# The experts' down product: its second half from one full-precision product to three fp32r products

## The chip, the cores and the metric

The kernel runs on one core of one Trainium2 chip. The metric is the time of one execution on the device in microseconds (us), the median of several runs. The engines are named as the profile names them: PE is TensorE's matmuls and PEld its weight loads, DVE is VectorE, ACT is ScalarE, POOL is GpSimd and SP is SyncE, which here only issues DMAs.

## What is computed

One layer of a decoder step on 2048 prompt tokens and 32 sample tokens, 1024 wide, all in f32: two mixers, an output projection, then a mixture of experts and a final norm. The change lies in the experts. Of them the reference says, cut to what matters:

```
idx, wts = hier_route(h2, w_rg, b_rg, w_re, b_re)      # 2 of 32 experts for each of 2080 tokens
def one_group(args):                                    # xg: 128 rows of one expert
    xg, e = args
    return (jax.nn.silu(xg @ w_gate[e]) * (xg @ w_up[e])) @ w_down[e]
y_sorted = yb[dest] * wts.reshape(-1)[order][:, None]
return jax.ops.segment_sum(y_sorted, tok_sorted, num_segments=n)
```

`w_gate[e]` and `w_up[e]` are 1024 x 256, `w_down[e]` is 256 x 1024.

## The kernel before

The mixers and the routing take the first 1380 us or so and are not touched. Then `experts` (line 1968) works through blocks of 128 rows that share an expert; in the profiled execution there are 50 blocks. A block b passes five steps on PE, and PE's loop `step` (line 2445) has them for different blocks in a fixed order: `gate_up(b)`, `turn(b + 1)`, `out(b - 1)`, `turn_h(b)`.

- `gate_up(b)`: 8 slices of 128 rows of the joined gate and up weights (512 columns), each as three fp32r products. A factor is split in a high part (its value rounded to fp32r) and a low part (the rest), and `three` (line 157) adds high x high, low x high and high x low in PSUM. That is 24 matmuls of 512 columns.
- `turn(b + 1)` (line 2409): 8 transposes turn the next block's gathered rows into two PSUM banks.
- `out(b - 1)`, the down product (line 2433): the 256 hidden columns are two halves of 128. For each of the two output banks the first half is done by `three`, and the second by one plain f32 matmul (line 2442) whose factors are `hidden_T_rest` and the raw weights in `expert_down`.
- `turn_h(b)` (line 2430): 2 transposes of the block's hidden rows.

ACT and DVE prepare the factors, also in a fixed order for each block. ACT's `step`: `silu(b)` (the tanh, line 2202, which waits for `gate_up(b)`), `turned(b + 1)` (the high part of the turned rows, line 2185), one half of the high part of the gate and up weights of block b + 2 (line 2198), `weigh(b - 1)` (the output times the route's weight, line 2224), `hidden(b)` (lines 2208 and 2209), `down_high(b)` (line 2216, 128 x 1024), the other half of the weights (line 2198), and `records(b + 1)`, a small DMA. DVE's `step`: `silu(b)` (lines 2318 and 2321), `turned(b + 1)` (the low part of the turned rows, line 2304), two halves of the low part of gate and up weights (line 2313, one for block b + 1, one for b + 2), `hidden_low(b)` (line 2330) and `down_low(b)` (line 2326, 128 x 1024).

Which slot of the weight ring a block uses is known only at run time, so the engines read it from a table in SBUF by `listed`, a load into a register of the engine's sequencer; ACT has three such loads between `turned` and the first half of the weights (one for the DMA `tokens`, two for `weights`). `out(b)` on PE waits for `d_lo` (from `down_low(b)`), `hT_lo` (from `hidden_low(b)`) and `y_out`. `gate_up(b + 1)` waits for `xT_lo` (from `turned(b + 1)` on DVE) and for `w_lo`. The turned rows `xT` have two pairs of buffers, for even and odd blocks.

Of the kernel before, what the change touches and what calls it, by code (L numbers as in the profile page):

```python
# [1967 lines left out]
def experts(nc, a, s, kept, sb, sem, ps, ring, downs, listing, ready, outs):  # L1968
# [4 lines left out]
    xT = [[sb(f"gathered_T{n}_{part}", [P, KD, P], F32R) for part in ("hi", "lo")] for n in range(2)]  # L1973
# [3 lines left out]
    hT = [sb(f"hidden_T_{part}", [P, P], F32R) for part in ("hi", "lo")]  # L1977
    hT_rest = sb("hidden_T_rest", [P, P])
    wd = [sb(f"down_{part}", [P, D], F32R) for part in ("hi", "lo")]
# [190 lines left out]
    def on_scalar(act):  # L2170
# [8 lines left out]
        def turned(b, slot, more=True):  # L2179
            par = slot % 2  # L2180
            act.wait_ge(x_turned, b + 1)
            if not isinstance(b, int) or b > 1:
                act.wait_ge(gu, b - 1)
            for n in range(2):
                last = nc.scalar.copy(xT[par][0][:, 4 * n:4 * n + 4, :], ps[n][:, :].rearrange("p (k m) -> p k m", m=P))
            last.then_inc(xT_hi, 1)
            if more:
                tokens(b + 4, slot)

        def weights(b, par, parts=(0, 1)):  # L2190
            slot = listed(act, 0, b)
            if 0 in parts:
                need = listed(act, 1, b)
                act.wait_ge(w_ready, need)
                if not isinstance(b, int) or b > 1:
                    act.wait_ge(gu, b - 1)
            for n in parts:
                nc.scalar.copy(wg[par][0][:, n * HG:(n + 1) * HG], ring[:, bass.ds(slot * GU + n * HG, HG)]).then_inc(w_hi, 1)  # L2198

# [4 lines left out]
        def hidden(b, par):  # L2204
# [3 lines left out]
            nc.scalar.activation(hT[0][:, :], ps[4][:, 0:P], ACT.Copy, scale=0.5)  # L2208
            nc.scalar.activation(hT_rest[:, :], ps[4][:, P:2 * P], ACT.Copy, scale=0.5).then_inc(hT_ready, 1)

        def down_high(b):
# [4 lines left out]
            nc.scalar.copy(wd[0][:, :], downs[:, bass.ds(slot * DOWN, D)]).then_inc(d_hi, 1)  # L2216
# [29 lines left out]
        def step(b, slot, landed, before):  # L2246
# [3 lines left out]
            weights(b + 2, par, (0,))  # L2250
# [3 lines left out]
            weights(b + 2, par, (1,))  # L2254
# [45 lines left out]
    def on_vector(dve):  # L2300
        def turned(b, par):
            dve.wait_ge(xT_hi, b + 1)
            for n in range(2):
                last = nc.vector.tensor_tensor(xT[par][1][:, 4 * n:4 * n + 4, :], ps[n][:, :].rearrange("p (k m) -> p k m", m=P),  # L2304
                                               xT[par][0][:, 4 * n:4 * n + 4, :].bitcast(F32), ALU.subtract)
# [17 lines left out]
        def down_low(b):  # L2323
            slot = listed(dve, 0, b)
            dve.wait_ge(d_hi, b + 1)
            nc.vector.tensor_tensor(wd[1][:, :], downs[:, bass.ds(slot * DOWN, D)], wd[0][:, :].bitcast(F32), ALU.subtract).then_inc(d_lo, 1)

        def hidden_low(b):
            dve.wait_ge(hT_ready, b + 1)
            nc.vector.scalar_tensor_tensor(out=hT[1][:, :], in0=ps[4][:, 0:P], scalar=0.5, in1=hT[0][:, :].bitcast(F32),  # L2330
                                           op0=ALU.mult, op1=ALU.subtract).then_inc(hT_lo, 1)

        def step(b, par):
            silu(b, par)
            turned(b + 1, 1 - par)
# [9 lines left out]
        turned(0, 0)  # L2345
        weights(1, 1)
        silu(0, 0)
        turned(1, 1)
# [16 lines left out]
        turned(b + 1, 1)  # L2365
# [34 lines left out]
    def on_tensor(pe):  # L2400
# [11 lines left out]
        def gate_up(b, par):  # L2412
# [4 lines left out]
            for k in range(KD):  # L2417
# [3 lines left out]
                last = three(nc.tensor, ps[2 + par][:, :], (xT[par][0][:, k, :], xT[par][1][:, k, :]),  # L2421
# [11 lines left out]
        def out(b, par):  # L2433
            slot = listed(pe, 0, b)
# [163 lines left out]
```

## Time and profile before

| | |
|---|---|
| median of 3 runs | 1967.78 us (1967.21 to 1970.19) |
| profiled execution, its own time | 1968.77 us |
| span of its trace | 1967.1 us, 1.67 us less than its own time |
| PE busy | 1878.7 us, 96% of the span |
| DVE busy | 1139.2 us, 58% |
| ACT busy | 793.0 us, 40% |
| experts' blocks, from the first gathered rows turned to the last down product | 1384.9 to about 1884.8 us |
| granted TensorE clock, mean of the span | 0.972 |

The span runs from the first to the last instruction. A busy share is a mean over stages with different limits; a matmul's busy time overlaps that of the next, so pitches (start to start) are read from the timeline, not from mean durations. An idle time in square brackets behind a row is that of the engine just before it, with what ended it.

### The profile page before, as it was taken

Reading aid. Unit: us, or ns where it says so; the run is one execution under the profiler, and the core shown is the slowest. Engines: PE = TensorE matmul, PEld = TensorE weight load, DVE = VectorE, ACT = ScalarE, POOL = GpSimd, SP = SyncE. Lnnn points to the kernel's source line nnn. Section 1 sums busy time; section 2 is a strip of 40 time slices with the busy share of each in tenths; the row PEclk is TensorE's granted clock in tenths of the full one; section 3 lists DMA queues with packets and bytes.
Section 4 is the critical chain, followed back from the end, with each engine's and each line's share of the span. In section 5 each row is a group of like instructions: output and inputs, shape, how many; then the busy total and the mean of one; then the engine's idle time right before and its main releaser. Section 6 shows DMA issues by size and latency. Waiting matters only on the chain.

```text
span 1967.1 us, 30340 instructions
## 1 busy us (share of the span) xinstructions
PE 1878.7 (96%) x9317; PEld 1432.8 (73%) x9318; DVE 1139.2 (58%) x1995; ACT 793.0 (40%) x1427; POOL 250.9 (13%) x336
## 2 busy tenths in 40 slices
PE   5999999999899999999899999995999999999987
PEld 2788778877567777777688888884677777777732
DVE  3777777777530000003555555556688888888748
ACT  3445445544320010003111211122577777777722
POOL 0111011101000000000111101111122222222211
PEclk7999999999899999999999999997999999999989
DMA  9212222222574445546534444435888645789987
GB/s 379 97 77 109 108 77 88 109 108 82 190 249 171 181 175 194 194 174 248 211 136 147 149 142 146 149 107 182 301 305 301 223 141 185 270 300 361 326 299 324
DMA packets 175594, 379.56 MB, mean 193 GB/s; under 512 B 32236, under 2 KB 104092, under 8 KB 168352
## 3 DMA queue, kind: packets, MB, share of 16 engines
q1 hardware_dynamic: 137520, 318.05, 44.8%
q0 software_dynamic: 20560, 52.32, 7.0%
q10 hardware_dynamic: 17472, 8.66, 1.5%
q8 instruction: 22, 0.36, 0.1%
q14 instruction: 20, 0.16, 0.0%
HBM read 293.58 MB, written 103.73 MB: 202 GB/s over the span
## 4 chain that ended last, share of the span: by engine, by line
PE 64%; DVE 4%; DMA 2%; issue 1%; ACT 1%; ACTq 1%; SPq 0%; DVEq 0%; POOL 0%; POOLq 0%
PE fin L160 17%; PE fin L162 17%; PE fin L161 17%; PE fin L2442 4%; PE fin L2409 2%; PE fin L1764 2%; PE fin L1803 1%; PE fin L1256 1%; PE fin L2454 1%; DVE expert_gate_up L2385 1%; DVE expert_gate_up L2389 1%; ACTq L2025 1%; DMA w_out_raw<-in_w_o 1%; DVE expert_down L2378 1%; DMA w_gate_raw<-in_w_in 1%
## 5 line engine op out<-in xcount | busy, mean ns | idle before, releaser
L2313 DVE TENSOR_TENSOR gate_up_lo<-expert_gate_up,gate_up_hi 128x2048 fp32r<-128x2048 f32 x98 | 223.7, 2287 | 12.5 <-ACT gate_up_hi L2198 12.0
L2198 ACT CAST gate_up_hi<-expert_gate_up 128x2048 fp32r x98 | 188.3, 1923 | 87.9 <-issue 84.6
L160 PE MATMUL mix<-w_mix_hi,hT_hi 128*128 128x512 f32 (+3 forms) x544 | 203.7, 375 | 3.8 <-DVE hT_lo L601 2.5
L1166 DVE SCALAR_TENSOR_TENSOR ma_rows<-tanh_rows,fin 128x512 f32<-128x512 f32 x32 | 20.6, 683 | 310.2 <-PE fin L162 159.8
L161 PE MATMUL mix<-w_mix_hi,hT_lo 128*128 128x512 f32 (+3 forms) x544 | 199.3, 366 | 0.0
L162 PE MATMUL mix<-w_mix_lo,hT_hi 128*128 128x512 f32 (+3 forms) x544 | 198.8, 365 | 0.0
L160 PE MATMUL fin<-gate_up_hi,gathered_T_hi 128*128 128x512 f32 x400 | 160.4, 401 | 3.0 <-DVE gathered_T_lo L2304 1.6
L162 PE MATMUL fin<-gate_up_lo,gathered_T_hi 128*128 128x512 f32 x400 | 156.3, 391 | 0.0
L161 PE MATMUL fin<-gate_up_hi,gathered_T_lo 128*128 128x512 f32 x400 | 155.6, 389 | 0.0
L160 PEld LDWEIGHTS mix<-w_mix_hi,hT_hi 128*128 128x128 f32 (+1 forms) x544 | 100.9, 185 | 37.1 <-issue 20.3
L162 PEld LDWEIGHTS mix<-w_mix_lo,hT_hi 128*128 128x128 f32 (+1 forms) x544 | 100.9, 186 | 19.2
L161 PEld LDWEIGHTS mix<-w_mix_hi,hT_lo 128*128 128x128 f32 (+1 forms) x544 | 101.1, 186 | 16.4
L2132 POOL DMA_INDIRECT weighted_rows<-y_block,row_records x50 | 61.8, 1236 | 365.6 <-ACT y_block L2224 343.4
L160 PE MATMUL fin<-w_gate_hi,h_parts_b 128*128 128x512 f32 x256 | 103.1, 403 | 5.5 <-issue 4.5
L160 PE MATMUL fin<-w_gate_hi,h_parts 128*128 128x512 f32 x256 | 103.1, 403 | 0.6 <-DVE w_gate_lo L1145 0.6
L2442 PE MATMUL fin<-expert_down,hidden_T_rest 128*128 x200 | 103.6, 600 | 0.0
L160 PE MATMUL fin<-w_out_hi,merged_T_hi 128*128 128x512 f32 x256 | 101.1, 395 | 2.4 <-issue 2.4
L162 PE MATMUL fin<-w_gate_lo,h_parts_b 128*128 128x512 f32 x256 | 100.8, 394 | 0.0
L161 PE MATMUL fin<-w_gate_hi,h_parts_b 128*128 128x512 f32 x256 | 100.7, 393 | 0.0
L160 PE MATMUL fin<-w_out_hi,mixer_parts 128*128 128x512 f32 x256 | 100.5, 393 | 0.0
L161 PE MATMUL fin<-w_gate_hi,h_parts 128*128 128x512 f32 x256 | 100.5, 393 | 0.0
L162 PE MATMUL fin<-w_gate_lo,h_parts 128*128 128x512 f32 x256 | 100.1, 391 | 0.0
(359 smaller groups left out, 3980.5 us busy)
## 6 DMA issues: line engine op xcount, KB each, us to landing
expert_gate_up<-in_w_gate SPq DMA_DIRECT2D x32, 1024.0 KB, 7.5
expert_gate_up<-in_w_up SPq DMA_DIRECT2D x32, 1024.0 KB, 11.6
expert_down<-in_w_down SPq DMA_DIRECT2D x32, 1024.0 KB, 12.4
h_parts<-hT_split SPq DMA_DIRECT2D x16, 1024.0 KB, 5.1
mixer_parts<-oT_split SPq DMA_DIRECT2D x32, 512.0 KB, 8.2
w_ada_part<-in_w_ada SPq DMA_DIRECT2D x16, 1024.0 KB, 10.6
h_parts_b<-hT_split SPq DMA_DIRECT2D x16, 1024.0 KB, 4.9
expert_down<-weighted_rows SPq DMA_DIRECT2D x12, 1024.0 KB, 8.4
```

What stands on the lines that cost most here:

```text
L160: nc_mm(out, left[0], right[0], start=first, stop=False)
L161: nc_mm(out, left[1], right[0], start=False, stop=False)
L162: return nc_mm(out, left[0], right[1], start=False, stop=last)
L1166: last = nc.vector.scalar_tensor_tensor(out=ma[:, par, at], in0=tg[:, at], scalar=1.0, in1=ps[2 + n][:, :], op0=ALU.add, op1=ALU.mult)
L1256: done = nc.tensor.matmul(ps[6 + half][32 * j:32 * j + R, :], c_now[half][:, :], wc[half][:, j, :], start=first, stop=last, tile_position= ...
L1764: last = nc.tensor.transpose(ps[bank + k // 4][:, (k % 4) * P:(k % 4 + 1) * P], src[:, k * P:(k + 1) * P], ident[:, :])
L1803: last = nc.tensor.matmul(ps[5][rows, 0:m], wr[:, j * KD // 2 + k, :], h2T[:, at], start=(k == 0), stop=(k == KD // 2 - 1), tile_position= ...
L2132: pool.indirect_dma_start(out=s["y2"], out_offset=bass.IndirectOffsetOnAxis(ap=rec[:, slot, 0:1].bitcast(U32), axis=0), in_=y[:, half(slot ...
L2198: nc.scalar.copy(wg[par][0][:, n * HG:(n + 1) * HG], ring[:, bass.ds(slot * GU + n * HG, HG)]).then_inc(w_hi, 1)
L2313: nc.vector.tensor_tensor(wg[par][1][:, at], ring[:, bass.ds(slot * GU + n * HG, HG)], wg[par][0][:, at].bitcast(F32), ALU.subtract).then_ ...
L2409: last = nc.tensor.transpose(ps[k // 4][:, (k % 4) * P:(k % 4 + 1) * P], xg[:, par, k * P:(k + 1) * P], ident[:, :])
L2442: last = nc.tensor.matmul(ps[5 + n][:, :], hT_rest[:, :], downs[:, bass.ds(slot * DOWN + D + n * 512, 512)], start=False, stop=True)
```

## The change

The second half of the down product is done like the first: for each bank six fp32r matmuls stand where three and one f32 matmul stood. So that both halves have a high and a low part:

- `hidden_T_rest` is gone; `hT` is 256 wide, and ACT writes its high part in one instruction instead of two, DVE its low part in one that is 256 wide instead of 128.
- `wd` is 2048 wide instead of 1024: `down_high` on ACT and `down_low` on DVE each stay one instruction, twice as wide.
- `xT`, the turned rows, has one pair of buffers instead of two, so ACT's `turned(b)` waits for `gu` to reach b instead of b - 1.
- ACT's second `weights` call takes the slot that the first has read, so one load from the table is gone; PE's `out` reads no slot, so another is gone.

```diff
-    xT = [[sb(f"gathered_T{n}_{part}", [P, KD, P], F32R) for part in ("hi", "lo")] for n in range(2)]
+    xT = [sb(f"gathered_T_{part}", [P, KD, P], F32R) for part in ("hi", "lo")]
...
-    hT = [sb(f"hidden_T_{part}", [P, P], F32R) for part in ("hi", "lo")]
-    hT_rest = sb("hidden_T_rest", [P, P])
-    wd = [sb(f"down_{part}", [P, D], F32R) for part in ("hi", "lo")]
+    hT = [sb(f"hidden_T_{part}", [P, 2 * P], F32R) for part in ("hi", "lo")]
+    wd = [sb(f"down_{part}", [P, DOWN], F32R) for part in ("hi", "lo")]
...
             act.wait_ge(x_turned, b + 1)
-            if not isinstance(b, int) or b > 1:
-                act.wait_ge(gu, b - 1)
+            if not isinstance(b, int) or b > 0:
+                act.wait_ge(gu, b)
...
-            nc.scalar.activation(hT[0][:, :], ps[4][:, 0:P], ACT.Copy, scale=0.5)
-            nc.scalar.activation(hT_rest[:, :], ps[4][:, P:2 * P], ACT.Copy, scale=0.5).then_inc(hT_ready, 1)
+            nc.scalar.activation(hT[0][:, :], ps[4][:, 0:2 * P], ACT.Copy, scale=0.5).then_inc(hT_ready, 1)
...
-            nc.scalar.copy(wd[0][:, :], downs[:, bass.ds(slot * DOWN, D)]).then_inc(d_hi, 1)
+            nc.scalar.copy(wd[0][:, :], downs[:, bass.ds(slot * DOWN, DOWN)]).then_inc(d_hi, 1)
...
-            weights(b + 2, par, (0,))
+            place = weights(b + 2, par, (0,))
             weigh(b - 1, (slot - 1) % 4, landed, before)
             hidden(b, par)
             down_high(b)
-            weights(b + 2, par, (1,))
+            weights(b + 2, par, (1,), place)
...
-            nc.vector.tensor_tensor(wd[1][:, :], downs[:, bass.ds(slot * DOWN, D)], wd[0][:, :].bitcast(F32), ALU.subtract).then_inc(d_lo, 1)
+            nc.vector.tensor_tensor(wd[1][:, :], downs[:, bass.ds(slot * DOWN, DOWN)], wd[0][:, :].bitcast(F32), ALU.subtract).then_inc(d_lo, 1)
...
-            nc.vector.scalar_tensor_tensor(out=hT[1][:, :], in0=ps[4][:, 0:P], scalar=0.5, in1=hT[0][:, :].bitcast(F32),
+            nc.vector.scalar_tensor_tensor(out=hT[1][:, :], in0=ps[4][:, 0:2 * P], scalar=0.5, in1=hT[0][:, :].bitcast(F32),
...
-        def out(b, par):
-            slot = listed(pe, 0, b)
+        def out(b):
             pe.wait_ge(d_lo, b + 1)
...
             for n in range(2):
-                at = slice(n * 512, (n + 1) * 512)
-                three(nc.tensor, ps[5 + n][:, :], (hT[0][:, :], hT[1][:, :]), (wd[0][:, at], wd[1][:, at]), True, False)
-                last = nc.tensor.matmul(ps[5 + n][:, :], hT_rest[:, :], downs[:, bass.ds(slot * DOWN + D + n * 512, 512)], start=False, stop=True)
+                for k in range(2):
+                    at, rows = slice(k * D + n * 512, k * D + (n + 1) * 512), slice(k * P, (k + 1) * P)
+                    last = three(nc.tensor, ps[5 + n][:, :], (hT[0][:, rows], hT[1][:, rows]), (wd[0][:, at], wd[1][:, at]), k == 0, k == 1)
```

The rows below are instructions of one engine in program order. On PE, in the experts' loop, from the transposes of the next block's rows (`gathered`) to the end of the first bank (fin5) of the down product, before:

```order
L2409 MATMUL fin1<-identity,gathered 128x128 x4
L2025 TENSOR_LOAD block_lists
L2025 ISA x2
L160 MATMUL fin5<-down_hi,hidden_T_hi 128x512
L161 MATMUL fin5<-down_hi,hidden_T_lo 128x512
L162 MATMUL fin5<-down_lo,hidden_T_hi 128x512
L2442 ISA
L2442 MATMUL fin5<-expert_down,hidden_T_rest 128x512
```

and now, at the same place (TENSOR_LOAD was the read of the slot):

```order
L2407 MATMUL fin1<-identity,gathered 128x128 x4
L160 MATMUL fin5<-down_hi,hidden_T_hi 128x512
L161 MATMUL fin5<-down_hi,hidden_T_lo 128x512
L162 MATMUL fin5<-down_lo,hidden_T_hi 128x512
L160 MATMUL fin5<-down_hi,hidden_T_hi 128x512
L161 MATMUL fin5<-down_hi,hidden_T_lo 128x512
L162 MATMUL fin5<-down_lo,hidden_T_hi 128x512
```

Nothing else stands between them: the f32 matmul and the slot's load have gone, three matmuls have come, and the bank fin6 after it has changed in the same way.

On ACT, in the experts' loop, from `weigh` (y_block) to the second half of the gate and up weights, before:

```order
L2224 ACTIVATE y_block<-fin,row_records 128x512 x2
L2208 ACTIVATE hidden_T_hi<-fin 128x128
L2209 ACTIVATE hidden_T_rest<-fin 128x128
L2025 ISA
L2025 TENSOR_LOAD block_lists
L2025 ISA x3
L2025 TENSOR_LOAD block_lists
L2025 ISA x2
L2216 ISA
L2216 COPY down_hi<-expert_down 128x1024
L2025 TENSOR_LOAD block_lists
L2025 ISA x2
```

and now:

```order
L2222 ACTIVATE y_block<-fin,row_records 128x512 x2
L2207 ACTIVATE hidden_T_hi<-fin 128x256
L2024 ISA
L2024 TENSOR_LOAD block_lists
L2024 ISA x3
L2024 TENSOR_LOAD block_lists
L2024 ISA x2
L2214 ISA
L2214 COPY down_hi<-expert_down 128x2048
L2196 ISA
L2196 COPY gate_up_hi<-expert_gate_up 128x2048
```

The order of the steps is the same. The copy into `down_hi` is twice as wide, and the load that stood between it and the next copy has gone.

## Rows read from the trace of the kernel before

**Rows 1.** The page: busy time of PE, its share of the span, its instructions.

```profile
PE 1878.7 (96%) x9317; PEld 1432.8 (73%) x9318; DVE 1139.2 (58%) x1995; ACT 793.0 (40%) x1427; POOL 250.9 (13%) x336
```

**Rows 2.** Busy time by engine from 1403.27 to 1840.37 us: 45 blocks.

```profile
core 0: us, PE busy (x) PEld busy (x) DVE busy (x) ACT busy (x) POOL busy (x), PEclk, DMA share, GB/s
1403.27:1840.37 437.10, 436.46 (x1982) 332.35 (x1981) 359.31 (x361) 339.26 (x450) 102.85 (x89) 1.00 0.77 270
```

**Rows 3.** Timeline, PE, one block: start us, busy us, engine, line, operation.

```profile
1510.60 1.04 PE L2409 MATMUL fin<-identity,gathered 128*128 128x128 f32 x8
1511.39 0.47 PE L160 MATMUL fin<-down_hi,hidden_T_hi 128*128 128x512 f32 x1
...
1513.26 0.40 PE L161 MATMUL fin<-down_hi,hidden_T_lo 128*128 128x512 f32 x1
...
1513.72 1.02 PE L2442 MATMUL fin<-expert_down,hidden_T_rest 128*128 x2
...
1514.58 0.38 PE L2430 MATMUL fin<-identity,hidden 128*128 128x128 f32 x2
...
1514.71 0.48 PE L160 MATMUL fin<-gate_up_hi,gathered_T_hi 128*128 128x512 f32 x1
...
1520.28 1.04 PE L2409 MATMUL fin<-identity,gathered 128*128 128x128 f32 x8
```

**Rows 4.** Timeline, ACT, the same block.

```profile
1511.10 0.40 ACT L2202 ACTIVATE tanh_e<-fin 128x256 f32<-128x256 f32 x1
1511.67 1.07 ACT L2185 CAST gathered_T_hi<-fin 128x512 fp32r<-128x512 f32 x2 [0.17 <-PE fin L2409]
...
1514.21 1.91 ACT L2198 CAST gate_up_hi<-expert_gate_up 128x2048 fp32r x1 [1.47 <-issue]
1516.03 1.26 ACT L2224 ACTIVATE y_block<-fin,row_records 128x512 f32<-128x512 f32 x2
1517.17 0.27 ACT L2208 ACTIVATE hidden_T_hi<-fin 128x128 fp32r<-128x128 f32 x1
...
1517.48 1.07 ACT L2216 CAST down_hi<-expert_down 128x1024 fp32r x1
...
1518.43 1.93 ACT L2198 CAST gate_up_hi<-expert_gate_up 128x2048 fp32r x1
1520.48 0.38 ACT L2202 ACTIVATE tanh_e<-fin 128x256 f32<-128x256 f32 x1
```

**Rows 5.** Timeline, DVE, the same block.

```profile
1511.54 0.42 DVE L2318 SCALAR_TENSOR_TENSOR tanh_e<-tanh_e,fin 128x256 f32<-128x256 f32 x1 [0.75 <-ACT tanh_e L2202]
...
1512.78 1.29 DVE L2304 TENSOR_TENSOR gathered_T_lo<-fin,gathered_T_hi 128x512 fp32r<-128x512 f32 x2 [0.36 <-ACT gathered_T_hi L2185]
1513.98 4.58 DVE L2313 TENSOR_TENSOR gate_up_lo<-expert_gate_up,gate_up_hi 128x2048 fp32r<-128x2048 f32 x2
1518.48 0.28 DVE L2330 SCALAR_TENSOR_TENSOR hidden_T_lo<-fin,hidden_T_hi 128x128 fp32r<-128x128 f32 x1
1518.70 1.22 DVE L2326 TENSOR_TENSOR down_lo<-expert_down,down_hi 128x1024 fp32r<-128x1024 f32 x1
```

**Rows 6.** Groups by line, 1480 to 1840 us: busy, mean; idle before, its end.

```profile
L2198 ACT CAST gate_up_hi<-expert_gate_up 128x2048 fp32r x75 | 144.3, 1924 | 62.2 <-issue 60.2 <-SPq L2030 2.0
```

**Rows 7.** Timeline, ACT: a short and the longest wait before that copy.

```profile
1553.38 1.91 ACT L2198 CAST gate_up_hi<-expert_gate_up 128x2048 fp32r x1 [1.44 <-issue]
...
1844.80 1.91 ACT L2198 CAST gate_up_hi<-expert_gate_up 128x2048 fp32r x1 [2.28 <-issue]
```

**Rows 8.** Timeline, last two blocks: DVE behind ACT, its idle time in brackets.

```profile
1867.58 1.05 ACT L2216 CAST down_hi<-expert_down 128x1024 fp32r x1 [0.26 <-issue]
...
1868.77 1.22 DVE L2326 TENSOR_TENSOR down_lo<-expert_down,down_hi 128x1024 fp32r<-128x1024 f32 x1 [1.13 <-ACT down_hi L2216]
...
1877.11 1.22 DVE L2326 TENSOR_TENSOR down_lo<-expert_down,down_hi 128x1024 fp32r<-128x1024 f32 x1 [4.54 <-ACT down_hi L2216]
```

**Rows 9.** Timeline, start of the loop: PE after DVE's low part of the turned rows.

```profile
1396.29 1.29 DVE L2304 TENSOR_TENSOR gathered_T_lo<-fin,gathered_T_hi 128x512 fp32r<-128x512 f32 x2 [0.68 <-ACT gathered_T_hi L2185]
...
1397.72 0.47 PE L160 MATMUL fin<-gate_up_hi,gathered_T_hi 128*128 128x512 f32 x1 [1.63 <-DVE gathered_T_lo L2304]
```

More of the change, by code:

```diff
@@ L2179, in turned @@
         def turned(b, slot, more=True):
-            par = slot % 2
             act.wait_ge(x_turned, b + 1)
-            if not isinstance(b, int) or b > 1:
-                act.wait_ge(gu, b - 1)
+            if not isinstance(b, int) or b > 0:
+                act.wait_ge(gu, b)
             for n in range(2):
-                last = nc.scalar.copy(xT[par][0][:, 4 * n:4 * n + 4, :], ps[n][:, :].rearrange("p (k m) -> p k m", m=P))
+                last = nc.scalar.copy(xT[0][:, 4 * n:4 * n + 4, :], ps[n][:, :].rearrange("p (k m) -> p k m", m=P))
             last.then_inc(xT_hi, 1)
@@ L2188, in turned, with weights @@
                 tokens(b + 4, slot)
-        def weights(b, par, parts=(0, 1)):
-            slot = listed(act, 0, b)
+        def weights(b, par, parts=(0, 1), slot=None):
+            slot = listed(act, 0, b) if slot is None else slot
             if 0 in parts:
@@ L2198, in weights @@
                 nc.scalar.copy(wg[par][0][:, n * HG:(n + 1) * HG], ring[:, bass.ds(slot * GU + n * HG, HG)]).then_inc(w_hi, 1)
+            return slot
         def silu(b, par):
@@ L2334, in step @@
             silu(b, par)
-            turned(b + 1, 1 - par)
+            turned(b + 1)
             weights(b + 1, 1 - par, (1,))
@@ L2344, in on_vector @@
             nc.vector.tensor_tensor(wg[0][1][:, at], ring[:, at], wg[0][0][:, at].bitcast(F32), ALU.subtract).then_inc(w_lo, 1)
-        turned(0, 0)
+        turned(0)
         weights(1, 1)
         silu(0, 0)
-        turned(1, 1)
+        turned(1)
         weights(2, 0, (0,))
@@ L2364, in on_vector @@
         silu(b, 0)
-        turned(b + 1, 1)
+        turned(b + 1)
         weights(b + 1, 1, (1,))
@@ L2420, in gate_up @@
                 at = slice(k * 2 * EH, (k + 1) * 2 * EH)
-                last = three(nc.tensor, ps[2 + par][:, :], (xT[par][0][:, k, :], xT[par][1][:, k, :]),
+                last = three(nc.tensor, ps[2 + par][:, :], (xT[0][:, k, :], xT[1][:, k, :]),
                              (wg[par][0][:, at], wg[par][1][:, at]), k == 0, k == KD - 1)
@@ L2447, in step @@
             turn(b + 1, 1 - par, n)
-            out(b - 1, 1 - par)
+            out(b - 1)
             turn_h(b, par)
@@ L2476, in on_tensor @@
         gate_up(fore * 2 + 3, 1)
-        out(fore * 2 + 2, 0)
+        out(fore * 2 + 2)
         turn_h(fore * 2 + 3, 1)
-        out(fore * 2 + 3, 1)
+        out(fore * 2 + 3)
         total = listed(pe, TOTAL, 0)
```

6 lines of the change are left out of this document (3 added, 3 removed).

## Prediction, made before the changed kernel was run

> **What bounds the kernel now.** I read the busy shares first: PE works 96% of the span [rows 1]. In the experts' loop it is nearly never idle: 436.46 of 437.10 us over 45 blocks, at the full granted clock, while DVE is busy 359.31 and ACT 339.26 [rows 2]. That is 9.71 us a block with a few stalls for data. The plain block is read from PE's timeline: I call T the moment when the transposes of the next block's rows start, which is also the end of the block's `gate_up`. T goes from 1510.60 to 1520.28, a period of 9.68 us, without a gap [rows 3]. So the block is set by PE alone, and the two engines beside it have slack, but little: ACT has no idle time between its copy at 1514.21 and the next tanh at 1520.48, and DVE waits under 1 us for that tanh [rows 4, 5]. These slacks decide, since the change takes from PE and gives to ACT and DVE.
>
> **What PE gains.** The down product lasts from 1511.39 to 1514.58, 3.19 us. In its second bank the f32 matmul holds PE from 1513.72 to 1514.58, 0.86 us, and two fp32r matmuls of the same shape stand 0.46 us apart (1513.26 to 1513.72), 0.23 each [rows 3]. Two f32 matmuls go (1.72 us), six fp32r ones come (1.38 us): the down product falls to 2.85 us, and a block that PE alone sets to 9.68 - 0.34 = 9.34 us. The slot's load on PE's sequencer goes too; it shows no gap now, so it is worth nothing.
>
> **What ACT and DVE pay.** ACT's copy of the down weights doubles from 1024 to 2048 columns. Its neighbour of exactly that shape takes 1.92 us instead of 1.07 and holds the engine from 1514.21 to 1516.03, 1.82 us; the copy now holds it from 1517.48 to 1518.43, 0.95 us [rows 4]. So 0.85 us more by duration, 0.87 by hold. DVE's low part of it goes from 1.23 us to the 2.29 of its own 2048-wide rows (4.58 for two), 1.06 more [rows 5]. The hidden rows' high part is one instruction of 256 columns instead of two of 128, which take 1517.17 to 1517.48, 0.31 us [rows 4]; the new form is not in the trace at this place. Between half of that and all of it, I take all, since a 256-wide tanh costs 0.40 by duration. DVE's hidden low part holds 0.22 us now (1518.48 to 1518.70) [rows 5]; doubled at most 0.44, and it ends long before what follows can start, as shown next. ACT's saved load stands after everything that waits, so it gives nothing.
>
> **Where that lands.** The chain that matters runs from T of a block b through ACT and DVE back to PE two blocks later, when `out(b)` needs the low part of its down weights. Before, in the shown block [rows 3 to 5]: ACT's first weights copy starts at T + 3.61. It does not wait for the engine but for the sequencer, which after passing the wait for the transposes reads three table entries and issues a DMA; the row says "issue", 1.47 us. Then come 1.82 for the copy, 1.14 for `weigh`, 0.31 for `hidden`: `down_high` starts at T + 6.88 and is done at T + 7.95. DVE gets to `down_low` at T + 8.10 and is done at T + 9.33. PE wants the result at the next T + 0.79, that is T + 10.47. Slack 1.14 us.
>
> After: `down_high` done at T + 6.88 + 1.92 = T + 8.80. DVE follows an ACT copy by 0.14 us (1867.58 + 1.05 to 1868.77) [rows 8], so `down_low` runs from T + 8.94 to T + 11.23; DVE has been idle since about T + 8.3 by then. PE follows DVE by another 0.14 (1396.29 + 1.29 to 1397.72) [rows 9]: `out(b)` can start at T + 11.37. PE wants it at T + 9.34 + 0.79 = T + 10.13. The slack of 1.14 has become a lack of 1.24 us.
>
> A lack in a chain over two blocks costs half of it for each. From the start of `out(b)` to the T two blocks after b, PE needs 2.85 + 0.13 (`turn_h`, 1514.58 to 1514.71) + 5.57 (`gate_up`, 1514.71 to 1520.28) = 8.55 us [rows 3]. So two blocks take 11.37 + 8.55 = 19.92, and one 9.96. This block is a quick one. The wait before the copy is 62.2 us over the 37 blocks from 1480 to 1840 (75 copies, two a block) [rows 6], 1.68 in the mean against 1.47 here; it goes from 1.44 to 2.28 [rows 7]. PE hides this spread now, the new chain would not. With 0.21 more the pair of blocks takes 20.13, and **one block 10.06 us, 0.38 more than the 9.68 now**. Over the 47 periods from block 1 to block 48 that is 17.9 us.
>
> **The ends.** In the last two blocks DVE already waits for `down_high`, 4.54 us in the last [rows 8], so there nothing covers the longer steps: 0.85 + 1.06 = 1.91 us more before the last down product, and the product itself is 0.34 us shorter or, at half the clock, 0.7; I take 0.5, which leaves 1.4. Of the stalls for data (9.71 against 9.68, 0.03 us a block or 1.4 in all) a half may vanish in the new waits, and the last product but one comes later by about as much, since DVE waited 1.13 us for it too [rows 8]; these two I set against each other. Sum: 17.9 + 1.4 = 19.3 us. The profiled execution took 1968.77 us (span 1967.1), so it would take 1988.1; it lies 0.99 above the median of 1967.78, so the median would be **1987.1 us, 1.0% slower**. What can be told from no change is about 0.2%, 4 us.
>
> **The rest of the change.** One pair of buffers for the turned rows makes ACT wait for `gate_up(b)` before it writes those of b + 1. Its tanh just ahead waits for the same, so this costs nothing. DVE's low part of them ends at T + 2.18 + 1.29 = T + 3.47, and PE wants it at T + 4.11 now [rows 3, 5]. After, DVE is free of the wider `down_low` at about the next T + 1.3 instead of starting its `silu` at T + 0.94, so this end moves to about T + 3.7, and PE's want to T + 4.8. It stays hidden. Queued behind DVE's new wait for `down_high` is only the next `silu`, and behind that these rows.
>
> **A rule against the change.** The row shows DVE idle before its tanh step and ACT never saturated as an engine (339.26 of 437.10 us) [rows 2, 5]. The Trainium skill (Perfetto Trace Analysis, Optimizing Scalar/DVE Operations) says that where these engines are not saturated but hold others up, "breaking up instructions may allow work to be completed sooner"; here one piece of 2048 is made of 1024. The price of that, from rows: in two pieces of 1024 `down_high` would end at T + 6.88 + 0.95 + 1.07 = T + 8.90, DVE would do the first piece meanwhile and start the second at T + 9.27, done at T + 10.50 instead of T + 11.23. Two blocks would take 0.73 us less, one 9.70 instead of 10.06. The change has one piece, so my sum stands at 10.06.
>
> **Rivals.** (1) **PE stays the bound**, 9.34 us a block: 48 x 0.34 = 16 us less, plus 1.4 at the end, 1953 us. For it speaks the plain busy share, and that DVE's sum for a block, 359.31 / 45 = 8.0 + 1.06 + 0.2 = 9.3 us, just fits. Its condition is that `down_low` is done by T + 9.99, so `down_high` by T + 7.56, though its start at T + 6.88 leaves 0.68 us for 1.92. It decides, against the kernel before, where the copy starts earlier than T + 3.05: two periods of 9.68 are 19.36, so the copy would have to start 0.77 us earlier than its mean of T + 3.82; the short wait shown, 1.44 us [rows 7], is only 0.24 below the mean. The same skill page (Identifying Performance Opportunities) says that one should relieve the most-contended engine; by the busy shares that is PE, and by that rule this rival would come true.
> (2) **ACT by itself sets the block**, if the chain through DVE is shorter than I think: tanh to tanh, From the copy at 1514.21 to the end of ACT's row at 1520.36 it has 6.15 us of work, with the wider copy 7.02; tanh and turned rows before that are 0.40 + 1.07, and with the 1.47 us of "issue" kept in full the loop is 9.96, less some 0.15 by which instructions overlap [rows 4]. At 9.83: 47 x 0.15 + 1.4 = 8 us more, 1976 us.
> (3) **The waits grow.** Two chains run side by side, for even and odd blocks; if their lateness meets (one block 9.34, the next 10.8) and the sequencer's loads wait for each other, a block costs 10.25: 47 x 0.57 + 1.4 = 28 us more, 1996 us. PE then waits over 0.9 us in every block; at the start of the loop it waited 1.63 us once [rows 9] and the clock of the stretch behind was full [rows 2], so I expect no loss of clock.
>
> **How the numbers follow.** My forecast (9.95 to 10.15 us a block) 0.74, rival 1 0.05, rival 2 0.10, rival 3 0.07, and 0.04 that two parts nearly cancel and the time stays within 0.2%. The means of the wait at its shortest and near its top give 9.95 and 10.15, +14 and +24 us; the two hand-overs of 0.14 and the 0.31 may be off by 0.2 together, 0.1 a block, 5 us. That and rival 2 give the low end, 1974, rival 3 the high end, 1996. Faster 0.05, same 0.05, slower 0.90.
>
> **What the profile would show.** PE's wait before the first down matmul for `down_low` on DVE, about 0.7 us a block and 30 to 36 us in all, where there is none now; DVE idle before `down_low` for ACT's `down_high`, 0.5 to 0.8 us a block; periods that alternate at first (near 9.34 and 10.7) and even out near 10.06; the f32 matmuls gone. I would be wrong if PE's idle time stayed near zero, or if it waited for the turned rows instead. Then another chain is late, or `down_high` starts earlier than T + 6.9.

## The result and the profile after

The changed kernel took 1985.29 us in the median (1984.45 to 1986.09), beside 1968.3 for the kernel before in the same comparison: a ratio of 1.008, 95% interval 1.0068 to 1.0092, 17.0 us more (13 to 18 by the interval). The forecast was 19.3 more. The profiled execution has a span of 1982.6 us (1967.1 before), 15.5 more.

The page, busy shares, against [rows 1]:

```profile
PE 1873.4 (94%) x9417; PEld 1452.5 (73%) x9417; DVE 1196.1 (60%) x1995; ACT 830.1 (42%) x1377; POOL 334.8 (17%) x336
```

The windows view over the stretch of [rows 2], same columns:

```profile
1403.27:1840.37 437.10, 417.16 (x2010) 339.47 (x2009) 398.58 (x351) 360.72 (x393) 177.64 (x86) 1.00 0.75 261
```

PE has 5.3 us less to do in the whole run and DVE 57 more. In the stretch where PE used to be idle for 0.64 us it is now idle for 19.94, still at the full granted clock. DVE's busy time went from 359.31 to 398.58 us and ACT's from 339.26 to 360.72, and both still have idle time.

PE's timeline: first and last T of the 47 periods, and a whole block with its neighbour, against [rows 3]:

```profile
1403.89 0.38 PE L2407 MATMUL fin<-identity,gathered 128*128 128x128 f32 x2
...
1515.45 1.04 PE L2407 MATMUL fin<-identity,gathered 128*128 128x128 f32 x8
1516.24 0.48 PE L160 MATMUL fin<-down_hi,hidden_T_hi 128*128 128x512 f32 x1
...
1518.85 0.39 PE L162 MATMUL fin<-down_lo,hidden_T_hi 128*128 128x512 f32 x1
1519.08 0.38 PE L2428 MATMUL fin<-identity,hidden 128*128 128x128 f32 x2
1519.21 0.48 PE L160 MATMUL fin<-gate_up_hi,gathered_T_hi 128*128 128x512 f32 x1
...
1524.77 1.03 PE L2407 MATMUL fin<-identity,gathered 128*128 128x128 f32 x8
1526.67 0.50 PE L160 MATMUL fin<-down_hi,hidden_T_hi 128*128 128x512 f32 x1 [0.87 <-DVE down_lo L2324]
...
1875.72 0.27 PE L2407 MATMUL fin<-identity,gathered 128*128 128x128 f32 x1
```

The down product is the twelve fp32r matmuls from 1516.24 to 1519.08, 2.84 us. The block from 1515.45 to 1524.77 is 9.32 us long, since nothing is late in it; the next down product should start at T + 0.79 = 1525.56 and starts at 1526.67, 1.11 us late. From 1403.89 to 1875.72 the 47 periods take 471.83 us, 10.04 each.

ACT's timeline of the same block, against [rows 4]:

```profile
1515.65 0.38 ACT L2201 ACTIVATE tanh_e<-fin 128x256 f32<-128x256 f32 x1 [0.27 <-PE fin L162]
...
1519.04 1.91 ACT L2196 CAST gate_up_hi<-expert_gate_up 128x2048 fp32r x1 [1.44 <-issue]
1520.85 1.25 ACT L2222 ACTIVATE y_block<-fin,row_records 128x512 f32<-128x512 f32 x2
...
1522.00 0.38 ACT L2207 ACTIVATE hidden_T_hi<-fin 128x256 fp32r<-128x256 f32 x1
1522.26 1.92 ACT L2214 CAST down_hi<-expert_down 128x2048 fp32r x1
1524.06 1.93 ACT L2196 CAST gate_up_hi<-expert_gate_up 128x2048 fp32r x1
1525.87 0.40 ACT L2201 ACTIVATE tanh_e<-fin 128x256 f32<-128x256 f32 x1
```

DVE's, against [rows 5]:

```profile
1517.63 1.29 DVE L2302 TENSOR_TENSOR gathered_T_lo<-fin,gathered_T_hi 128x512 fp32r<-128x512 f32 x2 [0.68 <-ACT gathered_T_hi L2183]
1518.83 4.56 DVE L2311 TENSOR_TENSOR gate_up_lo<-expert_gate_up,gate_up_hi 128x2048 fp32r<-128x2048 f32 x2
1523.31 0.42 DVE L2328 SCALAR_TENSOR_TENSOR hidden_T_lo<-fin,hidden_T_hi 128x256 fp32r<-128x256 f32 x1
1524.33 2.29 DVE L2324 TENSOR_TENSOR down_lo<-expert_down,down_hi 128x2048 fp32r<-128x2048 f32 x1 [0.60 <-issue]
```

With T = 1515.45: first weights copy at T + 3.59 after 1.44 us of "issue", `weigh` +5.40, `hidden` +6.55, `down_high` +6.81 (forecast +6.88), `down_low` +8.88 (forecast +8.94) after DVE sat idle for 0.60 us, done at +11.17. PE starts 0.05 us later, at +11.22. The row names "issue" for DVE's idle time, but `down_high` ends at 1522.26 + 1.92 = 1524.18, 0.15 before.

The waits view, 1403 to 1880 us, PE and then PE's weight loads, where [rows 2] left room for none:

```profile
PE fin L160 <- DVE down_lo L2324: 20.8, 37, 1.5
...
PEld fin L160 <- DVE down_lo L2324: 30.4, 40, 1.7
```

The chain of work, by line, over 1480 to 1840 us, before:

```profile
by line: PE fin L160 23.1%; PE fin L162 23.1%; PE fin L161 23.0%; PE fin L2442 17.2%; PE fin L2409 9.0%; PE fin L2430 2.2%; ACTq L2025 1.0%; issue 0.7%; ACT gate_up_hi L2198 0.4%; ACT y_block L2224 0.1%; ACTq L2173 0.1%; ACT hidden_T_rest L
```

and after:

```profile
by line: DVE down_lo L2324 12.8%; PE fin L160 12.4%; PE fin L162 11.0%; ACTq L2024 11.0%; PE fin L161 11.0%; issue 8.9%; ACT gate_up_hi L2196 7.0%; ACT down_hi L2214 6.5%; DVE gate_up_lo L2311 4.4%; PE fin L2407 3.0%; ACTq L2172 1.7%; SPq L
```

Before, the chain runs almost wholly through PE. After, over a third of it is `down_low`, `down_high`, the weights copy and ACT's sequencer reading its table (ACTq L2024, 11.0%).

**Where the 15.5 us are.** The first T comes 0.6 us later (1403.27 to 1403.89), which is there already at the first transposes of the experts (1384.93 to 1385.60), ahead of anything that was changed; the 47 periods take 471.83 instead of 458.12 us (+13.7), and from the last T to the end it is +1.2.

### The profile page after: what moved, and what is told of

It is laid out like the page before. It is cut to its first block, busy times and chain, and to the rows that moved or that the text cites. A ratio compares the mean times of both kernels' runs of the same rounds, so it can differ in the third digit from the quotient of the medians.

```text
span 1982.6 us, 30053 instructions
## 1 busy us (share of the span) xinstructions
PE 1873.4 (94%) x9417; PEld 1452.5 (73%) x9417; DVE 1196.1 (60%) x1995; ACT 830.1 (42%) x1377; POOL 334.8 (17%) x336
## 4 chain that ended last, share of the span: by engine, by line
PE 51%; DVE 8%; ACT 4%; ACTq 4%; issue 3%; DMA 2%; SPq 1%; DVEq 0%; POOL 0%; POOLq 0%
PE fin L160 15%; PE fin L162 15%; PE fin L161 15%; DVE down_lo L2324 3%; ACTq L2024 3%; ACT down_hi L2214 2%; PE fin L1764 2%; ACT gate_up_hi L2196 1%; DVE gate_up_lo L2311 1%; PE fin L1803 1%; PE fin L2407 1%; PE fin L1256 1%; PE fin L2451 1%; PE fin L2495 1%; DVE expert_gate_up L2383 1%
## 5 line engine op out<-in xcount | busy, mean ns | idle before, releaser
L2125 POOL DMA_INDIRECT gathered<-h_rows,row_tokens x50 | 134.7, 2693 | 37.1 <-issue 23.1
L2324 DVE TENSOR_TENSOR down_lo<-expert_down,down_hi 128x2048 fp32r<-128x2048 f32 x50 | 114.6, 2292 | 34.2 <-ACT down_hi L2214 22.9
L160 PE MATMUL fin<-down_hi,hidden_T_hi 128*128 128x512 f32 x200 | 84.7, 423 | 27.5 <-DVE down_lo L2324 21.2
L160 PE MATMUL fin<-w_gate_hi,h_parts 128*128 128x512 f32 x256 | 102.8, 402 | 0.6 <-DVE w_gate_lo L1145 0.6
```

The source lines that it names most:

```text
L160: nc_mm(out, left[0], right[0], start=first, stop=False)
L2125: pool.indirect_dma_start(out=xg[:, slot % 2, :], out_offset=None, in_=s["h2"], in_offset=bass.IndirectOffsetOnAxis(ap=idx[:, slot, 0:1].b ...
```

## Experiments

The theory: PE waits for a chain over two blocks, which the wider copy and the wider low part made longer than PE's own work. The rival: something else holds PE (the new matmuls themselves, the single pair of turned rows, ACT by its own sum). All ratios and differences are to the kernel before as it ran beside each set of runs (1968.3 to 1969.4 us in the median), if nothing else is said; "period" is the mean of the 47, read from PE's timeline as above.

**matmuls_only**: the new matmuls without the wider supply, so that the second half of the product uses the first half's weights and its result is not the layer's. The subtraction on DVE is narrowed in the same way.

```diff
- nc.scalar.copy(wd[0][:, :], downs[:, bass.ds(slot * DOWN, DOWN)]).then_inc(d_hi, 1)
+ nc.scalar.copy(wd[0][:, 0:D], downs[:, bass.ds(slot * DOWN, D)]).then_inc(d_hi, 1)
...
- at, rows = slice(k * D + n * 512, k * D + (n + 1) * 512), ...
+ at, rows = slice(n * 512, (n + 1) * 512), ...
```

> The changed kernel with its six fp32r matmuls for each bank, but down_high and down_low only 1024 columns wide as before; the second half of the down product uses the first half's weights, so its values are wrong and its time is that of the real one. Theory: this is what PE gains by itself, 9.34 us a block, 16 us less than before, 1952 us. Rival, the fp32r products cost more than 0.23 us each in this place, or the single pair of turned rows costs a wait: 1960 to 1985 us.

Measured: 1952.8 us, ratio 0.9926 (0.9911 to 0.9941), period 9.43, median 9.32. PE's gain is real and of the size forecast; the mean lies above the median since some blocks wait for gathered rows (1.7 us in all) and the last period is 11.2.

**splits_only**: the kernel before, with both parts made 2048 wide and one pair of turned rows, its f32 matmuls and its narrow hidden rows kept. The subtraction on DVE is widened like the copy.

```diff
- wd = [sb(f"down_{part}", [P, D], F32R) for part in ("hi", "lo")]
+ wd = [sb(f"down_{part}", [P, DOWN], F32R) for part in ("hi", "lo")]
...
- nc.scalar.copy(wd[0][:, :], downs[:, bass.ds(slot * DOWN, D)]).then_inc(d_hi, 1)
+ nc.scalar.copy(wd[0][:, :], downs[:, bass.ds(slot * DOWN, DOWN)]).then_inc(d_hi, 1)
```

> The kernel before with its f32 matmuls and narrow hidden rows, but down_high and down_low 2048 columns wide, and one pair of turned rows. Theory: this is what ACT and DVE cost by themselves. The chain over two blocks has the longer down product, 3.19 + 0.13 + 5.57 = 8.89 us after 11.5, so a block takes 10.2 us: 47 x 0.45 = 21 us and 2 at the end more than before, 1990 us. Rival, the wider copies are covered by PE's 9.68 us and the cost lies elsewhere: 1968 us.

Measured: 1994.3 us, ratio 1.0133 (1.0117 to 1.0148), period 10.19. The supply alone costs 25.0 us. The change takes 8.0 off that (25.0 - 17.0), 0.17 us in each of 47 periods (0.15 by the periods, 10.19 and 10.04). That is about half of the 0.34 that its product saves, as it should be where PE's work is in the chain once in two blocks. Without the chain the same saving is worth 16.5 us (matmuls_only).

**one_pair_only**: the kernel before with one pair of turned rows.

```diff
- xT = [[sb(f"gathered_T{n}_{part}", ...) for part in ("hi", "lo")] for n in range(2)]
+ xT = [[sb(f"gathered_T_{part}", ...) for part in ("hi", "lo")]] * 2
...
- if not isinstance(b, int) or b > 1:
-     act.wait_ge(gu, b - 1)
+ if not isinstance(b, int) or b > 0:
+     act.wait_ge(gu, b)
```

> The kernel before with one pair of buffers for the turned rows instead of two, and ACT's wait for them one block later. Theory: the tanh ahead waits for the same matmuls, so nothing changes: 1968 us, within 1. Rival, the single pair is the cause of the loss: up to 1985 us.

Measured: 1968.2 us, ratio 0.9997 (0.9988 to 1.0006). The single pair is free.

**pieces_both**: the change with `down_high` and `down_low` each in two pieces of 1024; PE still waits for the last.

```diff
- nc.scalar.copy(wd[0][:, :], downs[:, bass.ds(slot * DOWN, DOWN)]).then_inc(d_hi, 1)
+ for k in range(2):
+     nc.scalar.copy(wd[0][:, k * D:(k + 1) * D], downs[...]).then_inc(d_hi, 1)
...
- dve.wait_ge(d_hi, b + 1)
+ for k in range(2):
+     dve.wait_ge(d_hi, b * 2 + k + 1)
```

> The changed kernel with down_high and down_low each in two pieces of 1024 columns; PE still waits for the last piece. Chain theory, with the pieces overlapping as the Trainium skill (Perfetto Trace Analysis, Optimizing Scalar/DVE Operations) would have it: the second high piece ends 0.1 us later than the one piece did, DVE has then only 1.23 us left instead of 2.29, so out(b) starts about 0.9 us earlier and a block takes about 9.6 us: 1964 us. Rival, ACT's or DVE's work as a whole sets the block: two more instructions, so 1985 to 1990 us.

Measured: 1971.1 us, ratio 1.0009 (1.0 to 1.0019), period 9.79, median 9.68. It takes back 14 of the 17 us, 7 fewer than expected. Its row of `down_low` has no idle time left: DVE now comes to it straight from the work ahead, so the chain got shorter only until it met DVE's own row of work.

```profile
L2326 DVE TENSOR_TENSOR down_lo<-expert_down,down_hi 128x1024 fp32r<-128x1024 f32 x75 | 88.1, 1215 | 0.0
```

The Trainium skill (Perfetto Trace Analysis, Optimizing Scalar/DVE Operations) says that breaking up instructions may let work be completed sooner where these engines hold others up; this run agrees, with 14 us.

**low_pieces**: only `down_low` in two pieces of 1024, each with its own signal, and PE starts on the first half as soon as it is there.

```diff
- pe.wait_ge(d_lo, b + 1)
+ pe.wait_ge(d_lo, b * 2 + 1)
...
- for n in range(2):
-     for k in range(2):
+ for k in range(2):
+     if k == 1:
+         pe.wait_ge(d_lo, b * 2 + 2)
+     for n in range(2):
```

> The changed kernel with down_high in one piece, down_low in two of 1024 columns, and out(b) taking the first half of the hidden columns for both banks before the second, with a wait of its own for each piece. Chain theory: out(b) starts 1.06 us earlier, at about T + 10.3, and its first six matmuls (1.4 us) cover the second piece: (10.3 + 8.55) / 2 = 9.45 us a block, 28 us less than the changed kernel, 1957 us. Rival, the turned rows or ACT's work set the block: 1985 us.

Measured: 1967.7 us, ratio 0.9999 (0.999 to 1.0009), period 9.73, median 9.56. The time did not fall as far as expected. From T to the first down matmul PE is late by 9.2 us in all over the first 46 periods, where it was 30.6 in the changed kernel. But in most blocks ACT's second weights copy still ends after T + 10.4, that is about a microsecond after the next T, so the tanh, the turned rows and all of DVE's row start late, and now PE is late between `turn_h` and `gate_up` too, 4.2 us in all (0.0 in the changed kernel). One block, DVE and PE:

```profile
1542.29 1.28 DVE L2302 TENSOR_TENSOR gathered_T_lo<-fin,gathered_T_hi 128x512 fp32r<-128x512 f32 x2
...
1543.38 0.38 PE L2430 MATMUL fin<-identity,hidden 128*128 128x128 f32 x2
1543.70 0.49 PE L160 MATMUL fin<-gate_up_hi,gathered_T_hi 128*128 128x512 f32 x1
```

`gate_up` starts 0.32 us behind `turn_h` instead of 0.13, and 0.13 behind the end of the turned rows' low part. PE's new order hides a part of the chain, and ACT's lateness remains. The last period is 13.1 us long: PE waits for the low part of the gate and up weights, and then works at the lower of its two clocks for a while.

```profile
1853.28 0.63 PE L160 MATMUL fin<-gate_up_hi,gathered_T_hi 128*128 128x512 f32 x1 [1.94 <-DVE gate_up_lo L2311]
1853.30:1857.00 3.70, 3.70 (x9) 2.90 (x10) 3.10 (x3) 3.70 (x5) 1.27 (x1) 0.54 0.98 347
```

The second row is the windows view, where 0.54 is the granted clock as a share of 2.4 GHz, near the level of 1.2 GHz; the matmuls stand 0.43 us apart there instead of 0.23. The wait costs 2.2 us of this period and the clock 1.6.

**weigh_late**: in ACT's step, `hidden` and `down_high` ahead of `weigh(b - 1)`.

```diff
- weigh(b - 1, (slot - 1) % 4, landed, before)
  hidden(b, par)
  down_high(b)
+ weigh(b - 1, (slot - 1) % 4, landed, before)
```

> The changed kernel with one thing moved: on ACT, hidden(b) and down_high(b) stand ahead of weigh(b - 1). Chain theory (the block is set by the two-block chain copy of gate and up weights, weigh, hidden, down_high, down_low, out): down_high starts 1.15 us earlier, down_low starts when DVE reaches it, at T + 8.2 instead of T + 9.1, out(b) at T + 10.6, so a block takes (10.6 + 8.55) / 2 = 9.57 us instead of 10.04: 47 x 0.47 = 22 us less than the changed kernel, 1963 us. DVE's wait for down_high vanishes. Rival, ACT's work as a whole sets the block: the same work in another order, 1985 us. Rival, the single pair of turned rows is to blame: 1985 us.

Measured: 1986.0 us, ratio 1.0087 (1.007 to 1.0104), period 10.09. A clear miss: 1.14 us left the chain and nothing was won. The waits of PE, then of its weight loads:

```profile
PE fin L2407 <- DMA gathered<-h_rows,row_tokens: 12.3, 15, 1.4
PE fin L160 <- DVE down_lo L2324: 9.8, 18, 1.5
...
PEld fin L2407 <- DMA gathered<-h_rows,row_tokens: 20.1, 19, 1.8
PEld fin L160 <- DVE down_lo L2324: 16.1, 28, 1.8
```

`down_low` is waited for half as much (9.8 instead of 20.8 us), and the transposes wait for gathered rows in its place. PE's T and POOL's timeline say why:

```profile
1514.02 1.03 PE L2407 MATMUL fin<-identity,gathered 128*128 128x128 f32 x8
1514.73 1.72 POOL L2131 DMA_INDIRECT weighted_rows<-y_block,row_records  x1 [8.47 <-ACT y_block L2222]
...
1516.75 1.01 POOL L2125 DMA_INDIRECT gathered<-h_rows,row_tokens  x1 [0.30 <-issue]
```

POOL's scatter of block b - 1 waits for `weigh`, and the gather of b + 3 is queued behind the scatter. The weighing came later, so did the gather: 2.7 us after T here, where in the changed kernel those around the block shown start at 1514.38 and 1525.15, 1.1 us ahead of one T and 0.4 behind the next.

**late_and_pieces**: weigh_late with low_pieces.

> Both edits together: weigh after down_high, down_low in two pieces, out(b) by halves. Chain theory: the first piece is ready at T + 9.5, before PE wants it at T + 10.1, so PE is the bound again at 9.34 us a block: 33 us less than the changed kernel and 16 less than the kernel before, 1952 us, and PE's waits for down_low are gone. Rival, DVE's sum (8 us and the wider pieces, 9.3 us a block plus its own waits) sets it: 9.6 to 9.8 us, 1965 to 1974 us.

Measured: 1984.7 us, ratio 1.0079 (1.0062 to 1.0096), period 10.04. The same miss: PE waits 17.5 us for gathered rows and 0.5 for `down_low`. A shorter chain to `down_low` is worth nothing while the rows are the last to come.

**late_gather_early** and **late_pieces_gather** test that reading: the two kernels above, with POOL's gather one block further ahead (the start and the end of POOL's loop are adapted to that and not shown).

```diff
- gather(b + 2, (slot + 2) % 4, landed)
+ gather(b + 3, (slot + 3) % 4, landed)
  scatter(b - 1, (slot - 1) % 4)
```

> The kernel with weigh after down_high, which came out 23 us slower than I expected, with one thing more: on POOL the gather for block b + 3 stands ahead of the scatter of block b - 1 instead of behind it. Theory of the miss: weigh later means the scatter later, and the gather queued behind it lands too late for turn; PE waited 32.4 us for gathered rows. Then these waits vanish and a block takes the 9.57 us first expected: 1963 us. Rival, the rows come late since the DMA engines are full: the waits stay, 1980 to 1986 us.

> The same edit on POOL in the kernel with weigh after down_high and down_low in two pieces, which took 1984.7 us where 1952 was expected. Theory: without the waits for gathered rows PE is the bound, 9.34 us a block, 1952 to 1955 us. Rival, DMA engines full: 1980 us or more.

Measured: 1974.5 us, ratio 1.0027 (1.0017 to 1.0036), and 1966.5 us, ratio 0.9982 (0.997 to 0.9994); periods 9.83 and 9.63, medians 9.70 and 9.47. In both, no wait for gathered rows is left, so the reading of the miss holds, and it was worth 11.5 and 18.2 us. (The 32.4 us in the first expectation adds PE's 12.3 and its weight loads' 20.1, which overlap.) The rest stayed. In the first kernel:

```profile
L2329 DVE TENSOR_TENSOR down_lo<-expert_down,down_hi 128x2048 fp32r<-128x2048 f32 x37 | 84.4, 2281 | 0.0
```

DVE never idles before `down_low`, though `down_high` is done early: it is DVE's row of work that ends last, and that row starts when ACT's tanh comes. With `weigh` behind `down_high` ACT's second weights copy starts at T + 9.1 in the mean (8.65 to 9.76), where it was 8.8 in the changed kernel, and the tanh follows late, 1.1 us behind T in the mean. In the second kernel PE waits for the turned rows (3.6 us over 10 waits).

**early_loads**: ACT reads the two table entries for the next weights ahead of `silu` and `turned`, so they stand ahead of the waits for `gate_up` and for the transposes and not behind them.

```diff
  par = slot % 2
+ place, need = listed(act, 0, b + 2), listed(act, 1, b + 2)
  silu(b, par)
  turned(b + 1, (slot + 1) % 4)
- place = weights(b + 2, par, (0,))
+ weights(b + 2, par, (0,), place, need)
```

> The changed kernel with ACT's two table reads for the next gate and up weights moved ahead of the tanh, where ACT's sequencer has nothing to do. Theory: the first copy starts near T + 2.3 instead of T + 3.7, weigh then waits for the down product before it, down_high starts near T + 5.9, down_low when DVE reaches it at T + 8.2, and a block takes 9.57 us: 1963 us. Rival, the reads are not in the chain or ACT's engine time sets the block: 1985 us.

Measured: 1964.5 us, ratio 0.9974 (0.9965 to 0.9984), period 9.61. No work was taken from any engine, two reads were moved, and the change's 17 us became 4.8 less than before. ACT's timeline:

```profile
1520.04 0.39 ACT L2201 ACTIVATE tanh_e<-fin 128x256 f32<-128x256 f32 x1 [0.21 <-PE fin L162]
...
1522.19 1.92 ACT L2196 CAST gate_up_hi<-expert_gate_up 128x2048 fp32r x1 [0.20 <-issue]
...
1525.30 0.38 ACT L2207 ACTIVATE hidden_T_hi<-fin 128x256 fp32r<-128x256 f32 x1
1525.66 1.91 ACT L2214 CAST down_hi<-expert_down 128x2048 fp32r x1
```

With T = 1519.85 the copy starts at T + 2.34 instead of T + 3.59, after 0.20 us of "issue". Over 1480 to 1840 us the wait before this copy falls from 56.5 to 15.9 us:

```profile
L2196 ACT CAST gate_up_hi<-expert_gate_up 128x2048 fp32r x76 | 145.8, 1918 | 15.9 <-issue 14.4 <-SPq L2029 1.6
...
L2325 DVE TENSOR_TENSOR down_lo<-expert_down,down_hi 128x2048 fp32r<-128x2048 f32 x38 | 86.7, 2283 | 0.9 <-ACT down_hi L2214 0.8
```

`down_low` starts at T + 8.1, again with DVE's own work as the last to end: of the 1.25 us won on the copy the chain got 0.75.

**loads_and_pieces**: early_loads with low_pieces.

> The changed kernel with both edits that leave ACT's order alone: the table reads for the weights ahead of the tanh, and down_low in two pieces with out(b) by halves. Chain theory: the first piece is ready at T + 9.4, before PE wants it at T + 10.1, and weigh stays early, so the gathers are in time; PE is the bound at 9.34 us a block, with stalls for data and the loop's end as in the run with the matmuls alone: 1953 us, 16 less than before. Rival, DVE's sum or the small stalls that kept the run with pieces alone at 9.66 us a block set it: 1960 to 1967 us.

Measured: 1953.8 us, ratio 0.9918 (0.9905 to 0.9932), 15.6 us less than before; period 9.38, median 9.32. It beats both kernels, and lies within 1 us of matmuls_only, which leaves out the wider copy and the wider subtraction. Its chain over 1480 to 1840 us:

```profile
by line: PE fin L162 29.3%; PE fin L161 29.3%; PE fin L160 29.2%; PE fin L2410 9.5%; PE fin L2431 2.4%; issue 0.4%
```

The chain is PE's again, now without the f32 line. Two T's in its timeline, two blocks apart, with 2 x 9.32 us between them:

```profile
1517.60 1.03 PE L2410 MATMUL fin<-identity,gathered 128*128 128x128 f32 x8
...
1536.24 0.27 PE L2410 MATMUL fin<-identity,gathered 128*128 128x128 f32 x1
```

## Why the prediction was right

The direction, the cause and the range were right: 1987.1 us forecast, 1985.3 measured. Not every term was. One by one:

**What PE gains.** Forecast 0.34 us a block, down product 2.85 and PE alone 9.34; measured 2.84 and 9.32. matmuls_only shows it as the whole effect.

**What ACT and DVE pay.** The copy takes 1.92 us and the low part 2.29, as forecast. The 256-wide hidden step holds ACT for 0.26 (1522.00 to 1522.26), not 0.31.

**Where that lands.** `out(b)` starts at T + 11.22 against the T + 11.37 forecast: DVE follows ACT by 0.15 us here (forecast 0.14), but PE follows DVE by 0.05, not 0.14. The 0.14 came from PE's wait for the turned rows [rows 9], where only the same pair of engines was alike. From `out(b)` to the T after it the 8.55 us held: 1516.24 to 1524.77 is 8.53. The spread before the copy was sized well too: over blocks 2 to 47 the copy starts at T + 3.78 in the mean (forecast 3.82) and `down_low` ends at T + 11.36. With 0.05 and 8.53 us that makes 9.97 us a block, of the 10.02 measured.

**The term that was mis-sized** is the loop, "one block 10.06 us, 0.38 more than the 9.68 now" and "Over the 47 periods from block 1 to block 48 that is 17.9 us". It measured 13.7. Three parts of the gap of 4.2 can be read from the T's. The first 46 periods are 10.02 in the mean, not 10.06, mostly by the shorter hand-over and the shorter hidden step: 1.9 us. Before, the same 46 took 446.78 us (1403.27 to 1850.05), 9.71 each, so 1.5 us of stalls for data were there to be swallowed; I had set half of them against a later last product. The last period, out of the loop, was already 11.34 us long before (1850.05 to 1861.39) and is 11.0 now, so it took 0.7 us less of the lengthening than a plain one would. Against this stands, in the whole run, the 0.6 us from ahead of the experts, which no part of the forecast meant; that it makes the forecast look closer is chance.

**The ends.** Forecast +1.4, measured +1.2. The last `down_low`:

```profile
1892.25 2.29 DVE L2324 TENSOR_TENSOR down_lo<-expert_down,down_hi 128x2048 fp32r<-128x2048 f32 x1 [5.73 <-ACT down_hi L2214]
```

It starts 0.14 us after `down_high` (1890.21 + 1.90), as in [rows 8].

**PE's waits.** I expected 30 to 36 us in all; PE's rows show 20.8 over 37 waits. The rows are shorter than the lateness: in the block shown the idle time reads 0.87 while the start is 1.11 late. With that 0.24 for each of the 37, the lateness is about 30 us. PE's timeline gives the same: over the first 46 periods the step from T to the first down matmul is 30.6 us longer than 46 times its shortest, 0.79, and no other step is longer than its shortest by more than 1.6. The periods were to alternate at first and then even out. They do both by turns: 15 in a row lie between 9.73 and 10.11, but around the block shown they are 9.32, 11.09, 9.32 and 10.45. A quick block leaves the next chain late, and the pair costs about the same either way.

**The rest of the change.** The single pair costs nothing (one_pair_only), and the rule of breaking up instructions was rightly weighed as speaking against one piece: its price, 9.70 us a block for two pieces, met a median of 9.68 in pieces_both (9.79 in the mean).

**The rivals.** The first, PE stays the bound, had the wrong outcome for this kernel but the right condition: it "decides ... where the copy starts earlier than T + 3.05" against the kernel before. early_loads put the copy at T + 2.34 and came out faster, by 4.8 us. The Trainium skill (Perfetto Trace Analysis, Identifying Performance Opportunities) says to relieve the most-contended engine. Relief of PE alone agrees (16.5 us less in matmuls_only), and the change as a whole does not, since its price fell on the engines that were about 1.1 us from being late. The second, ACT alone at 9.83 (9.81 by its own terms), falls: ACT starts anew from PE's T in every block. In the block shown its tanh is at T + 0.20 and its copy at T + 3.59; in the next the tanh is 0.9 later (1525.87, T + 1.10) and the copy comes at 1528.61, T + 3.84, only 0.25 later. The third, waits that grow to 10.25 a block, is seen in single blocks only.

**Where my experiments' expectations failed**, I had followed one chain and taken its neighbours as given. In weigh_late I moved the step that releases POOL's scatter and didn't follow what is queued behind that scatter. In low_pieces, pieces_both and late_gather_early I took the start of DVE's row as fixed at T + 2.18, while it depends on a tanh that ACT reaches late. What stays open is why two periods in low_pieces are near 11 us (the first of the loop, which is 11.06 in the changed kernel too, and one behind a copy of ACT that came at T + 4.88 after 2.73 us of "issue"), and the sum of small losses between the medians and the means of all these kernels.

## What to carry to other kernels

Ahead of moving work off the busiest engine, measure how long before its deadline each result of the other engines arrives: here ACT and DVE were a fifth idle, but only 1.14 us from being late in a chain over two blocks, and 1.9 us were added to it. In such a chain look for what is no work at all, such as an engine that passes a wait and only then reads its table; moving two reads ahead of the wait recovered 21 us here, and letting the consumer start on half of the operand gave 11 more. Of a step that is moved, follow also the queue behind whatever it releases.

## What the runs showed of the hardware

POOL's gather (an indirect DMA, whose row is POOL's own part of it) takes longer while a certain instruction of DVE runs. Before, one block, DVE and POOL:

```profile
1606.53 1.23 DVE L2326 TENSOR_TENSOR down_lo<-expert_down,down_hi 128x1024 fp32r<-128x1024 f32 x1
...
1607.58 1.06 POOL L2126 DMA_INDIRECT gathered<-h_rows,row_tokens  x1 [0.30 <-issue]
```

After:

```profile
1603.87 2.29 DVE L2324 TENSOR_TENSOR down_lo<-expert_down,down_hi 128x2048 fp32r<-128x2048 f32 x1 [0.60 <-ACT down_hi L2214]
...
1604.13 2.92 POOL L2125 DMA_INDIRECT gathered<-h_rows,row_tokens  x1 [0.30 <-issue]
```

Before, `down_low` ends at 1607.76 and the gather at 1608.64; after, at 1606.16 and 1607.05. So in both the gather ends 0.88 to 0.89 us after the end of a subtraction of DVE that reads two operands in SBUF, however long that one still runs. With the 1024-wide form the gather takes 1155 ns in the mean (matmuls_only), with the 2048-wide one 2847 (after) and 2956 (splits_only), and in weigh_late, where it comes when DVE does other work, 1014. The rows are those of the changed kernel, splits_only, matmuls_only and weigh_late, in this order:

```profile
L2125 POOL DMA_INDIRECT gathered<-h_rows,row_tokens x36 | 102.5, 2847 | 11.6 <-issue 11.6
```

```profile
L2126 POOL DMA_INDIRECT gathered<-h_rows,row_tokens x36 | 106.4, 2956 | 11.6 <-issue 11.6
```

```profile
L2125 POOL DMA_INDIRECT gathered<-h_rows,row_tokens x38 | 43.9, 1155 | 12.2 <-issue 12.2
```

```profile
L2125 POOL DMA_INDIRECT gathered<-h_rows,row_tokens x36 | 36.5, 1014 | 11.6 <-issue 11.6
```

This is why the page has POOL at 334.8 us, where it was at 250.9 [rows 1]. It cost no time here, since no wait of PE names the gathered rows. The ends move together in every block: from 1480 to 1840 us all 36 gathers of the changed kernel end 0.88 to 0.89 us after a `down_low` and take 2.3 to 2.9 us, while the 36 of weigh_late, none of which starts beside such a subtraction, take 1.01 to 1.02. And in pieces_both, where the subtraction is in two pieces of 1024, the gather is back near its old length (1058 ns in the mean in the kernel before):

```profile
L2125 POOL DMA_INDIRECT gathered<-h_rows,row_tokens x37 | 43.4, 1174 | 11.9 <-issue 11.9
```

So the length of one DVE instruction sets that of the gather; what in the engines makes it so is not shown. The Trainium skill (SBUF — State Buffer, SBUF: two separate sides) describes a port pair that VectorE and GpSimd share, held for a whole instruction by a VectorE operation with two inputs in SBUF against a GpSimd operation that reads SBUF. The rows agree with a hold until the instruction's end, and show 0.88 us from the one's end to the other's.

The other surprise is the price of ACT's table reads. Two of them stand between the tanh's wait and the copy, and taking them out of there moved the copy by 1.25 us. That is 0.6 us each, with the small instructions around each read, as much as a third of a 2048-wide copy.
